# Taking the gathered rows ahead of the slab work instead of behind it, in one loop of VectorE

## The chip, the cores and the metric

The kernel runs on one core of one Trainium2 chip. The metric is the device time of one launch in microseconds. A profile of one execution was taken with the hardware profiler; the times beside it are plain runs of the same kernel.

## The reference, cut to what matters

Two layers of a decoder trunk over 512 tokens of width 1024. Each layer has a mixer (attention and a gated delta rule), then a PEER layer of 16384 experts, then a gated embedding. The change lies in the second half of the PEER layer:

```python
def peer(xn, wq, subkeys, u_tab, v_tab):     # u_tab, v_tab: 16384 x 1024
    ...
    idx = ...                                # 8 heads x 16 experts for each token
    gate = jax.nn.softmax(top_v, axis=-1)
    def block(args):
        xb, ib, gb = args
        h = jnp.einsum('md,med->me', xb, u_tab[ib])
        return jnp.einsum('me,med->md', gb * jax.nn.gelu(h, approximate=False), v_tab[ib])
```

## The kernel before, in words

**Two ways for two groups of tokens.** For the first 384 tokens nothing is gathered. The kernel multiplies them with all of u_tab, applies Gelu, multiplies with gates that are zero for the experts that were not chosen, and multiplies with all of v_tab. Both tables pass through as 128 slabs of 128 x 1024 each. For the last 128 tokens, one token per partition, the chosen rows are gathered: 128 rows of u_tab and then 128 of v_tab for each token, 512 KB per gather for all partitions together (128 x 1024 numbers).

**Exact float32 from a faster format.** Each slab `raw` is split: ScalarE writes `whi` (split_hi), VectorE `wlo = raw - whi` (split_lo, line 366), and TensorE multiplies three times (lines 369 to 371), 24 matmuls of 384 columns for a slab. A ring of four slots holds raw, whi and wlo (RING = 4), and the splits run three slabs ahead (AHEAD = 3). SyncE loads raw again as soon as split_lo is done with the slot.

**The value stretch.** It is the product with v_tab, 128 steps r, eight to a group (`eight_values`, one version for each engine), at the end of the PEER layer. In a step:
- ScalarE: split_hi of slab r+3, then w_high of r+2 (a copy of act_w that gives w_hi). In steps 1 and 5 of a group it also issues two loads, h_sb and g_sb (768 KB each, lines 771 and 773), the hidden values and gates of four later steps; two slots, read four steps later.
- VectorE: split_lo of slab r+3, then weigh of r+3 (act_w = h_sb x g_sb, line 1630), then w_low of r+2 (w_lo = act_w - w_hi, line 1635). Then, as long as gathered rows are left, `work`: one or two of them.
- TensorE: waits for w_lo and wlo of its step, then the 24 matmuls.

**The gathered rows.** GpSimd issues the gathers (line 515) in order into four buffers (GR = 4): gather n waits until row n-4 was used (gath_used). `dot` (line 1606) multiplies a row of u_tab with the token and sums it up; 48 of the 128 dots lie in the value stretch, in its first four groups, 12 to a group. Behind them VectorE clears acc, ScalarE applies Gelu, and the weights w_tok are made (lines 1685 to 1692). Then `add_row` (line 1669) adds w_tok times a row of v_tab to acc: 12 to a group over ten groups, then 8 in one group, then none in the last. With 12 to a group the steps take 1, 2, 1, 2, ... rows. Each waits for its gather's landing (gath_loaded).

In the stage ahead of the value stretch, the last 16 slabs of u_tab and two of the embedding are worked on; dots go with the first 16 of its 18 steps.

**Order.** Every engine runs its instructions in the order written. What orders the engines among each other is semaphores alone.

Of the kernel before, what the change touches and what calls it, by code (L numbers as in the profile page):

```python
# [73 lines left out]
GR = 4  # L74
# [46 lines left out]
def trunk(nc, x_t, p_t, slabs, u_rows, w_ba, subkeys, params, consts_d, out_t):  # L121
# [4 lines left out]
    with ExitStack() as ctx:  # L126
# [234 lines left out]
        def split_lo(dve, n, slot=None):  # L361
            k = n % RING if slot is None else slot
            dve.wait_ge(s_slab_hi, n + 1)
            if slot is not None or n >= RING:
                dve.wait_ge(s_used, n - RING + 1)
            nc.vector.tensor_tensor(wlo[k][:], raw[k][:], whi[k][:].bitcast(F32), ALU.subtract).then_inc(s_slab_lo, 1)  # L366
# [820 lines left out]
        def _(dve):  # L1187
# [3 lines left out]
            with dve.Fori(0, DEPTH) as layer:  # L1191
# [55 lines left out]
                for n in range(28):  # L1247
                    split_lo(dve, n + AHEAD)
                    if n < 12:

                        c = n
# [370 lines left out]
                def weigh(j, c, s, turn):  # L1622

                    dve.wait_ge(hg_loaded[s], turn * 32 + 32)
                    if not (isinstance(j, int) and j < 2):
                        dve.wait_ge(S["w_lo_ready"], j - 1)

                    def tokens(x):
                        return x.rearrange("p (s t) -> p s t", t=TG)
                    V.tensor_tensor(tokens(act_w[c % 2][:, 0:TD]), tokens(h_sb[s][:, c, :]), g_sb[s][:, :, c, :],  # L1630
                                    ALU.mult).then_inc(S["w_ready"], 1)

                def w_low(j, r):
                    dve.wait_ge(S["w_hi_ready"], j + 1)
                    V.tensor_tensor(w_lo[r % WR][:], act_w[r % 2][:, 0:TD], w_hi[r % WR][:].bitcast(F32),  # L1635
                                    ALU.subtract).then_inc(S["w_lo_ready"], 1)
# [35 lines left out]
                def eight_values(it, final, work=(), per=0, base=0):  # L1672

                    for r in range(8):
                        if not (final and r == 7):
                            split_lo(dve, it * 8 + (S_V + r + AHEAD), (S_V + r + AHEAD) % RING)
                        if not (final and r >= 5):
                            weigh(it * 8 + (r + 3), (r + 3) % VB, (r + 3) // VB % 2, it + (r + 3) // 8)
                        if not (final and r >= 6):
                            w_low(it * 8 + (r + 2), r + 2)  # L1680
                        for c in range(per * r // 8, per * (r + 1) // 8):
                            work(base + c, c % GR)
                with dve.Fori(0, V_DOTS) as it:
                    eight_values(it, False, dot, V_STEP, it * V_STEP + (DOT_GATE + DOT_TAIL))
                dve.wait_ge(S["gath_used"], P)
# [7 lines left out]
                with dve.Fori(V_DOTS, V_DOTS + V_ADDS) as it:  # L1693
                    eight_values(it, False, add_row, V_STEP, it * V_STEP - V_DOTS * V_STEP)
                for it in range(V_DOTS + V_ADDS, NKEYS // 8):
                    first = it == V_DOTS + V_ADDS
                    eight_values(it, it == NKEYS // 8 - 1, add_row, P - V_ADDS * V_STEP if first else 0, V_ADDS * V_STEP)
                    if first:
                        dve.wait_ge(S["gath_used"], N_GATH)
                        V.tensor_tensor(acc_sum[:], acc[0][:], acc[1][:], ALU.add).then_inc(S["acc_ready"], 1)  # L1700
# [118 lines left out]
```

## Time and profile before

| | |
|---|---|
| median of 3 runs | 4026.31 us |
| the runs | 4024.33, 4026.31, 4032.18 us |
| the profiled execution's own time | 4032.18 us |
| its span in the profile | 4030.4 us |
| busy: TensorE matmul, VectorE, ScalarE, GpSimd | 92%, 70%, 36%, 31% of the span |
| mean granted TensorE clock | 0.947 |
| moved by DMA | 814.31 MB, mean 202 GB/s |

The busy shares are averages over stages with different limits. The profile names instructions by their line in the kernel, so that the helper lines 366 (split_lo) and 369 to 371 (the three products) hold work of several stages; the tile names keep these apart. Where an engine stood idle, the profile gives what ended the wait.

### The profile page before, as it was taken

Reading aid. Unit: us, or ns where it says so; the run is one execution under the profiler, and the core shown is the slowest. Engines: PE = TensorE matmul, PEld = TensorE weight load, DVE = VectorE, ACT = ScalarE, POOL = GpSimd, SP = SyncE. Lnnn points to the kernel's source line nnn. Section 1 sums busy time; section 2 is a strip of 40 time slices with the busy share of each in tenths; the row PEclk is TensorE's granted clock in tenths of the full one; section 3 lists DMA queues with packets and bytes.
Section 4 is the critical chain, followed back from the end, with each engine's and each line's share of the span. In section 5 each row is a group of like instructions: output and inputs, shape, how many; then the busy total and the mean of one; then the engine's idle time right before and its main releaser. Section 6 shows DMA issues by size and latency. Waiting matters only on the chain.

```text
span 4030.4 us, 62652 instructions
## 1 busy us (share of the span) xinstructions
PE 3698.9 (92%) x21058; PEld 3479.6 (86%) x21058; DVE 2813.4 (70%) x5900; ACT 1460.2 (36%) x2136; POOL 1244.0 (31%) x1052
## 2 busy tenths in 40 slices
PE   7988889999998999999899888899999979989997
PEld 5877779999998998999778776799999979889996
DVE  6245446888886888888562544478898867788885
ACT  4321133334664333333333111233356643333333
POOL 0000000213775445544000000011247744466640
PEclk9988879999999999999999887899999999999998
DMA  3200014445888999999322000244468898999991
GB/s 131 74 11 1 1 42 146 145 152 199 305 295 313 325 374 369 367 367 363 99 79 74 1 1 1 69 141 151 150 220 302 300 320 316 355 349 361 374 371 69
DMA packets 340514, 814.31 MB, mean 202 GB/s; under 512 B 25328, under 2 KB 189424, under 8 KB 336752
## 3 DMA queue, kind: packets, MB, share of 16 engines
q1 hardware_dynamic: 92592, 339.05, 23.7%
q0 software_dynamic: 73728, 268.47, 17.8%
q10 hardware_dynamic: 174016, 204.50, 15.2%
q8 instruction: 102, 1.67, 0.2%
q14 instruction: 76, 0.62, 0.0%
HBM read 709.16 MB, written 102.76 MB: 201 GB/s over the span
## 4 chain that ended last, share of the span: by engine, by line
PE 62%; DMA 19%; DVE 12%; issue 4%; ACT 1%; ACTq 1%; DVEq 1%; POOL 1%; SPq 0%; POOLq 0%; PEldq 0%
PE bank L369 15%; PE bank L370 15%; PE bank L371 15%; DMA g_sb<-gates_dram 9%; DMA gath<-slabs,rows_of 8%; PE bank L1113 4%; PE bank L939 3%; PE bank L392 2%; PE bank L1032 1%; DVE wlo L366 1%; PE bank L416 1%; DVE acc L1669 1%; DMA gath<-u_rows,rows_of 1%; PE bank L1022 1%; PE bank L1069 1%
## 5 line engine op out<-in xcount | busy, mean ns | idle before, releaser
L366 DVE TENSOR_TENSOR wlo<-raw,whi 128x1024 fp32r<-128x1024 f32 x636 | 803.1, 1263 | 466.4 <-ACT whi L359 433.3
L369 PE MATMUL bank<-act_hi,whi 128*128 128x384 f32 (+1 forms) x3008 | 1083.1, 360 | 43.4 <-ACT hst L695 21.8
L370 PE MATMUL bank<-act_lo,whi 128*128 128x384 f32 (+1 forms) x3008 | 1068.9, 355 | 0.0
L371 PE MATMUL bank<-act_hi,wlo 128*128 128x384 f32 (+1 forms) x3008 | 1067.9, 355 | 0.0
L359 ACT ACTIVATE whi<-raw 128x1024 fp32r<-128x1024 f32 x636 | 674.5, 1061 | 461.1 <-PE bank L371 395.9
L369 PE MATMUL bank<-w_hi,whi 128*128 128x384 f32 x2048 | 701.2, 342 | 76.8 <-DVE w_lo L1635 76.7
L370 PE MATMUL bank<-w_lo,whi 128*128 128x384 f32 x2048 | 693.9, 339 | 0.0
L371 PE MATMUL bank<-w_hi,wlo 128*128 128x384 f32 x2048 | 693.4, 339 | 0.0
L507 POOL TENSOR_TENSOR onehot<-onehot,cidx 128x800 f32<-128x800 f32 x56 | 124.0, 2245 | 1819.5 <-DVEq L1521 1819.5
L369 PEld LDWEIGHTS bank<-act_hi,whi 128*128 128x128 f32 x3008 | 572.1, 190 | 91.4 <-ACT hst L695 22.4
L371 PEld LDWEIGHTS bank<-act_hi,wlo 128*128 128x128 f32 x3008 | 571.4, 190 | 39.6
L370 PEld LDWEIGHTS bank<-act_lo,whi 128*128 128x128 f32 x3008 | 572.6, 190 | 36.7
L515 POOL DMA_INDIRECT gath<-slabs,rows_of x256 | 451.0, 1762 | 345.2 <-DVE acc L1669 317.4
L515 POOL DMA_INDIRECT gath<-u_rows,rows_of x256 | 355.2, 1387 | 494.0 <-DVE gath L1606 379.0
L369 PEld LDWEIGHTS bank<-w_hi,whi 128*128 128x128 f32 x2048 | 391.3, 191 | 95.3 <-issue 90.2
L1669 DVE SCALAR_TENSOR_TENSOR acc<-gath,hi_spare,acc 128x1024 f32<-128x1024 f32 x256 | 324.3, 1279 | 112.7 <-DMA gath<-slabs,rows_of 110.9
L370 PEld LDWEIGHTS bank<-w_lo,whi 128*128 128x128 f32 x2048 | 391.6, 191 | 0.0
L371 PEld LDWEIGHTS bank<-w_hi,wlo 128*128 128x128 f32 x2048 | 391.5, 191 | 0.0
L695 ACT ACTIVATE hst<-bank 128x384 f32<-128x384 f32 x256 | 125.9, 492 | 625.7 <-PE bank L371 590.5
L1606 DVE SCALAR_TENSOR_TENSOR gath<-gath,lo_spare 128x1024 f32<-128x1024 f32 x256 | 308.3, 1217 | 29.5 <-DMA gath<-u_rows,rows_of 27.8
L782 ACT ACTIVATE w_hi<-act_w 128x384 fp32r<-128x384 f32 x256 | 133.5, 521 | 384.9 <-DVE act_w L1630 379.7
L531 POOL TENSOR_SCALAR hot<-consts,n_cols 128x128 f32<-128x128 f32 x288 | 226.7, 796 | 0.0
(287 smaller groups left out, 4070.7 us busy)
## 6 DMA issues: line engine op xcount, KB each, us to landing
raw<-slabs SPq DMA_DIRECT2D x636, 512.0 KB
hidden_dram<-hst ACTq DMA_DIRECT2D x256, 192.0 KB
gates_dram<-stage ACTq DMA_DIRECT2D x24, 2048.0 KB
h_sb<-hidden_dram ACTq DMA_DIRECT2D x64, 768.0 KB
g_sb<-gates_dram ACTq DMA_DIRECT2D x64, 768.0 KB
gath<-u_rows,rows_of POOLq DMA_INDIRECT x256
gath<-slabs,rows_of POOLq DMA_INDIRECT x256
res<-x_t SPq DMA_DIRECT2D x1, 2048.0 KB, 9.2
```

Of the source, the lines that this page charges most:

```text
L359: nc.scalar.activation(whi[k][:], raw[k][:], ACT.Copy).then_inc(s_slab_hi, 1)
L366: nc.vector.tensor_tensor(wlo[k][:], raw[k][:], whi[k][:].bitcast(F32), ALU.subtract).then_inc(s_slab_lo, 1)
L369: nc.tensor.matmul(out, a_hi, b_hi, start=first, stop=False)
L370: nc.tensor.matmul(out, a_hi, b_lo, start=False, stop=False)
L371: return nc.tensor.matmul(out, a_lo, b_hi, start=False, stop=last)
L515: nc.gpsimd.indirect_dma_start(gath[n % GR][:].rearrange("p k c -> p (k c)"), None, table, bass.IndirectOffsetOnAxis(ap=rows_of[:, n // P, ...
L531: last = nc.gpsimd.tensor_scalar(hot1[b % 2][:, tok, :], iota, n1_cols[b % 2][:, tok:tok + 1], None, ALU.is_equal)
L695: nc.scalar.activation(hst[k][:], bank[2 + k % 2][:, 0:TD], ACT.Gelu).then_inc(S["u_gelu"], 1)
L782: nc.scalar.activation(w_hi[r][:], act_w[r % 2][:, 0:TD], ACT.Copy).then_inc(S["w_hi_ready"], 1)
L1113: last = nc.tensor.matmul(heads(4 + i % 4)[:, s, :], hot1[b % 2][:, tok, :], hot2[b % 2][:, tok, :], start=True, stop=True)
L1606: V.scalar_tensor_tensor(gath[r][:], gath[r][:], 1.0, x_nat, ALU.mult, ALU.mult, accum_out=col).then_inc(S["gath_used"], 1)
L1669: V.scalar_tensor_tensor(acc[r % 2][:], gath[r][:], col, acc[r % 2][:], ALU.mult, ALU.add).then_inc(S["gath_used"], 1)
```

## The change

In VectorE's `eight_values`, the inner loop over `work` moves from the end of a step to its beginning. The gathered rows of a step are taken before split_lo, weigh and w_low of the same step instead of after them. This holds for all groups with rows, with dots and with added rows. The number of rows for each step, all instructions and all waits stay.

```diff
                 def eight_values(it, final, work=(), per=0, base=0):
 
                     for r in range(8):
+                        for c in range(per * r // 8, per * (r + 1) // 8):
+                            work(base + c, c % GR)
                         if not (final and r == 7):
                             split_lo(dve, it * 8 + (S_V + r + AHEAD), (S_V + r + AHEAD) % RING)
                         if not (final and r >= 5):
                             weigh(it * 8 + (r + 3), (r + 3) % VB, (r + 3) // VB % 2, it + (r + 3) // 8)
                         if not (final and r >= 6):
                             w_low(it * 8 + (r + 2), r + 2)
-                        for c in range(per * r // 8, per * (r + 1) // 8):
-                            work(base + c, c % GR)
```

## Rows read from the trace of the kernel before

**Rows 1.** The page's slices: busy tenths and GB/s in 40 equal slices of the span.
```profile
PE   7988889999998999999899888899999979989997
...
DVE  6245446888886888888562544478898867788885
...
DMA  3200014445888999999322000244468898999991
GB/s 131 74 11 1 1 42 146 145 152 199 305 295 313 325 374 369 367 367 363 99 79 74 1 1 1 69 141 151 150 220 302 300 320 316 355 349 361 374 371 69
```

**Rows 2.** Groups by line, shapes apart: count, busy us, mean ns, idle before, releaser.
```profile
L366 DVE TENSOR_TENSOR wlo<-raw,whi 128x1024 fp32r<-128x1024 f32 x636 | 803.1, 1263 | 466.4 <-ACT whi L359 433.3 <-DVE topi L1482 11.7 <-DVE topv L1478 9.1
L369 PE MATMUL bank<-w_hi,whi 128*128 128x384 f32 x2048 | 701.2, 342 | 76.8 <-DVE w_lo L1635 76.7
...
L1669 DVE SCALAR_TENSOR_TENSOR acc<-gath,hi_spare,acc 128x1024 f32<-128x1024 f32 x256 | 324.3, 1279 | 112.7 <-DMA gath<-slabs,rows_of 110.9 <-issue 1.5
...
L1630 DVE TENSOR_TENSOR act_w<-h_sb,g_sb 128x384 f32<-128x384 f32 x256 | 141.0, 551 | 44.7 <-DMA g_sb<-gates_dram 44.1
```

**Rows 3.** Windows: us, busy PE, PEld, DVE, ACT, POOL, PEclk, DMA share, GB/s.
```profile
1374.30:1500.80 126.50, 121.50 (x692) 119.38 (x691) 107.41 (x169) 43.87 (x57) 61.47 (x42) 1.00 1.03 377
1521.40:1893.00 371.60, 346.20 (x1923) 339.75 (x1923) 313.64 (x361) 126.37 (x160) 197.80 (x120) 0.98 1.00 365
3371.40:3507.40 136.00, 125.22 (x691) 124.03 (x690) 107.18 (x169) 42.46 (x57) 63.17 (x42) 0.95 0.98 350
3529.70:3901.00 371.30, 344.67 (x1921) 338.37 (x1921) 313.22 (x361) 126.63 (x160) 227.44 (x120) 0.98 1.00 365
1920.00:1950.00 30.00, 30.00 (x176) 29.90 (x175) 19.00 (x26) 10.57 (x15) 0.00 (x0) 1.00 0.37 129
```

**Rows 4.** ScalarE's queue in order of time: two issues of g_sb, layer 0.
```profile
1521.01 0.40 ACTq L773 DMA_DIRECT2D g_sb<-gates_dram  x1
...
1892.59 0.40 ACTq L773 DMA_DIRECT2D g_sb<-gates_dram  x1
```

**Rows 5.** VectorE in order of time, in a turn of layer 0: start, us.
```profile
1587.53 1.28 DVE L1669 SCALAR_TENSOR_TENSOR acc<-gath,hi_spare,acc 128x1024 f32<-128x1024 f32 x1 [0.70 <-DMA gath<-slabs,rows_of]
1590.21 1.28 DVE L1669 SCALAR_TENSOR_TENSOR acc<-gath,hi_spare,acc 128x1024 f32<-128x1024 f32 x1 [1.40 <-DMA gath<-slabs,rows_of]
1591.41 1.22 DVE L366 TENSOR_TENSOR wlo<-raw,whi 128x1024 fp32r<-128x1024 f32 x1
1592.55 0.55 DVE L1630 TENSOR_TENSOR act_w<-h_sb,g_sb 128x384 f32<-128x384 f32 x1
1593.02 0.55 DVE L1635 TENSOR_TENSOR w_lo<-act_w,w_hi 128x384 fp32r<-128x384 f32 x1
1593.49 1.28 DVE L1669 SCALAR_TENSOR_TENSOR acc<-gath,hi_spare,acc 128x1024 f32<-128x1024 f32 x1
1594.68 1.22 DVE L366 TENSOR_TENSOR wlo<-raw,whi 128x1024 fp32r<-128x1024 f32 x1
```

**Rows 6.** The chain of waits in two turns of layer 0: start, us.
```profile
1576.30 20.25 DMA g_sb<-gates_dram
...
1598.81 0.26 issue
1599.07 10.09 DMA gath<-slabs,rows_of
...
1614.19 11.13 DMA gath<-slabs,rows_of
```

**Rows 7.** VectorE and TensorE at the start and behind the dots, layer 0.
```profile
1371.05 1.23 DVE L366 TENSOR_TENSOR wlo<-raw,whi 128x1024 fp32r<-128x1024 f32 x1 [1.04 <-ACT whi L359]
...
1518.35 1.23 DVE L366 TENSOR_TENSOR wlo<-raw,whi 128x1024 fp32r<-128x1024 f32 x1 [0.38 <-ACT whi L359]
...
1520.64 0.68 PE L369 MATMUL bank<-w_hi,whi 128*128 128x384 f32 x1 [3.27 <-DVE w_lo L1635]
```

**Rows 8.** VectorE in the dots of layer 1: the longest wait there.
```profile
3398.13 0.56 DVE L1630 TENSOR_TENSOR act_w<-h_sb,g_sb 128x384 f32<-128x384 f32 x1 [7.39 <-DMA g_sb<-gates_dram]
```

## The prediction

> **What bounds the kernel now.** I read the page's slices first, then the groups of instructions by line, then the busy time of each engine in windows laid over the stretch that the diff touches, and last the instructions and the chain of waits inside one turn of that stretch.
>
> The slices [rows 1] show two alike halves, one per layer. In slices 15 to 19 and 35 to 39 TensorE and the DMA engines are at 9 tenths (TensorE once at 8), VectorE mostly at 8, with 349 to 374 GB/s. That is the value stretch, the only place where the diff acts: everything outside it is untouched, and only what happens in it can move the end. It is 128 steps per layer, one step per slab of peer_v.
>
> The groups [rows 2] give its durations. TensorE lost 76.7 us in the two layers waiting for w_lo from VectorE. VectorE for its part lost 110.9 us in front of add_row's multiply-add, waiting for the gathered row, and 44.1 us in front of weigh's product, waiting for g_sb. So the question is what sets the pace of the gathered rows and of the h_sb/g_sb loads.
>
> I write S for what one step asks of VectorE besides rows (split_lo, weigh, w_low) and a to f for the six gathered rows of a **turn** of four steps, which is also the distance of two h_sb/g_sb loads. V_STEP is 12 per eight steps, so the counts per step are 1, 2, 1, 2. The order before, read from the loop, is S0 a, S1 b c, S2 d, S3 e f. In the trace [rows 5] S takes 2.08 us (1591.41 to 1593.49) and an added row 1.19 us (1593.49 to 1594.68). A turn is 4 x 2.08 + 6 x 1.19 = 15.5 us of VectorE.
>
> TensorE alone needs 24 matmuls per step. Where nothing holds it back it does 176 in 30 us (the last window of [rows 3]), so 4.09 us per step and 16.4 us per turn.
>
> What the turn really takes: from one g_sb issue at 1521.01 to the twentieth after it at 1892.59 [rows 4] are 371.6 us, 18.58 us per turn. VectorE would be done in 15.5 and TensorE in 16.4; the granted clock of 0.98 there takes little from it. In the same window the DMA share is 1.00 at 365 GB/s. One turn moves four slabs and six rows of 512 KB each and 768 KB each of h_sb and g_sb, 6.82 MB, and 6.82 MB in 18.58 us is 367 GB/s. The same window of layer 1 takes 371.3 us, also 365 GB/s [rows 3]. There GpSimd was busy 227 us instead of 198, so the layers differ inside, and the length agrees within 0.1%. I read this as transfers setting the pace: the waits in front of the rows (e and f, 0.70 and 1.40 us in the turn of [rows 5]) are where the surplus of VectorE's time shows, 3.1 us per turn.
>
> **The change part by part.** It adds and removes no instruction and no semaphore. Each call of dot or add_row in eight_values moves from behind S to in front of it. The order of a turn becomes a S0, b c S1, d S2, e f S3. As the loop runs round, the cyclic order is the same kind of chain. What changes is that one row more (in front of even steps) or two more (odd steps) precede each S.
>
> *The pace of the turn.* The bytes stay, so a turn bound by transfers stays at 18.58 us: 0 change. I can bound that from both sides. Downward, the windows with dots run at 377 GB/s in layer 0 (the first window of [rows 3]); 6.82 MB at that pace is 18.08 us, 0.5 us less over 40 adding turns, -20 us. Upward, by the ring of gathers, below. I take 0, because two layers with different insides agree.
>
> The Trainium skill, page "DMA: Bandwidth & Descriptors", section "Where 436 GB/s comes from", puts the HBM side of one core near 358 GB/s and the SBUF side near 435. The 365 to 377 GB/s here lie by the lower figure. At 435 a turn would be an estimated 15.7 us and TensorE's 16.4 would bind, so by the upper figure there would be room of 2.2 us per turn; by the lower there is none.
>
> *The start.* Before, S0 of the stretch finds VectorE idle for 1.04 us, waiting for ScalarE's whi, which waits for TensorE [rows 7]. The first row now fills that gap: its slot is gathered already, since steps 16 and 17 of the stage before take no rows. It costs 1.19 - 1.04 = 0.15 us, which TensorE's lead hides. Without that cover it would be 1.2 us per layer.
>
> *The shift of the work.* Every S now has one or two rows in front of it that came after. TensorE's operands wait for S, so where transfers bind, TensorE is later by one row of 512 KB at 367 GB/s, 1.43 us. This would come back if the stretch ended bound by transfers. It does not: after 120 rows the last but one group of eight steps takes one row per step and the last none, and there TensorE is at 100% with the DMA share at 0.37 (the last window of [rows 3]). So I book +1.43 us per layer, from below 0 (the lead of TensorE hides it), from above two rows, 2.9 us.
>
> *Between dots and adds.* VectorE clears acc, waits for Gelu and then had 0.38 us of idle in front of S0, waiting for whi [rows 7]. The first add_row now fills this: -0.38 us per layer. Its row is there, since GpSimd issues the first three value rows as the last dots free their slots. ScalarE, which waits for tok_dots in front of its Gelu and its next split, gets it at the same point: the last two dots and S7 only swap. TensorE stood 3.27 us in front of the first w_lo behind this barrier [rows 7]; this stays.
>
> *What is queued behind the moved waits.* A late row now holds split_lo, weigh and w_low of its own step. Behind split_lo waits SP's queue (it reloads raw after slab_lo), behind weigh ScalarE's w_high and, at steps 1 and 5, the load of h_sb and g_sb, behind w_low TensorE. Before, the same late row held the same three of the next step. GpSimd's queue is only reached through gath_used and sees the same count per turn. A late g_sb, on the other hand, holds S1, and behind it stood b and c; now b and c are done before it and only d waits.
>
> *The sum.* 2 x (1.43 - 0.38) = +2.1 us. The profiled execution took 4032.18 us with a span of 4030.4, so it would go to 4034.3. It was the slowest of the three; on the median of 4026.31 the same sum gives 4028.4, rounded 4028.
>
> **The rivals.** A difference of 0.2%, 8 us, is about what a measurement of this kernel can tell from no change.
>
> *No change that can be told* (as above): 4028, with its own range 4020 to 4036. For it: equal length of 20 turns in both layers at a DMA share of 1.00. Against: 377 GB/s in another window shows that 365 is not a hard ceiling.
>
> *Faster: a late g_sb no longer stands in front of b and c.* The chain of waits runs g_sb 20.25 us, then a row's gather 10.09 us, then one of 11.13 us [rows 6]: the wait for g_sb delays b, whose gather is late for f. With b and c in front of S1 the two waits lie side by side. Also g_sb is needed 1.19 us later after its load (eight rows instead of seven lie between). The clearest place is the dots of layer 1: VectorE stood 7.39 us for g_sb [rows 8], and seven turns took 136.0 us against 126.5 in layer 0 [rows 3]. If that heals, -9.5 us, 4028 - 9.5 = 4019. If the adding turns also gain half of the bound of 20 us, 4009. Against it: with the row comes 512 KB more in front of the same g_sb, 1.43 us of transfer for 1.19 us of respite, and g_sb's waits in the adding turns are small. The same page of the Trainium skill, section "Queues, rings and completion order", says that a DMA engine serves its queues in turn, packet by packet; the 20 us of a load whose bytes alone would need 4 agree with it, and by this rule more rows in front means a later g_sb.
>
> *Slower: f has too short a window.* A ring of four lets row n's gather start when row n-4 is done. A row that is the second of a pair (c, f) has three rows and two S before it, 3 x 1.19 + 2 x 2.08 = 7.7 us; the others have 9.8. The slow gathers are those issued just behind the load of h_sb and g_sb, at the end of S0. Before, the first behind it was e's, issued after a, with 9.8 us; now it is f's, issued after b, with 7.7. With 0.26 us to the issue and 11.13 us to landing [rows 6] f waits 11.39 - 7.73 = 3.7 us; with 10.09 us it is 2.6. The turn has 3.1 us to give. So the upper row makes a turn 0.5 us longer, over 56 turns (48 dots and 120 rows by six are 28 per layer) +30 us, and the middle of both rows makes nothing. It decides from a landing time of 10.6 us on. I price it at 10.9 us: 0.3 x 56 = +17 us, 4028 + 17 = 4045. For it: it is a latency, which the share of 1.00 doesn't exclude. Against: it assumes that the gather takes as long with fewer rows queued ahead of it.
>
> **How the numbers follow.** No change 0.43, faster 0.29, slower 0.28. The likeliest gives 4028. The range takes in the faster case with half of its bound, 4009, and the slower at its price, 4045: 4009 to 4045, and leaves out the ends at -30 and +30 for about 2 in 10. The chances of faster and slower by over 0.2% are those of the cases: a healed layer 1 alone (4019 against 4026) lies just short of the line or on it, and some of the slower case also falls short, so 0.28, 0.45, 0.27.
>
> **What the profile of the changed kernel would show.** The distance of two g_sb issues over the 20 adding turns: 18.5 to 18.7 us if transfers bind, 18.1 or less if faster, 18.9 or more with f's wait near 3.7 us. The waits should gather on one row per turn (f) instead of e and f. The idle of 0.38 us in front of S0 behind the barrier, and that of 1.04 at the start, should be gone. In layer 1, the dots' seven turns tell whether the 136.0 us heal. TensorE's last value matmul should come about 1 us later per layer. The prediction is wrong if the DMA share falls below 0.97 in the adding turns (then latency binds), or if GB/s rises above 370.

## The result and the profile after

The changed kernel took 4088.94 us (median of 4 runs, 4076.26 to 4102.03), the kernel before 4025.32 us beside it (4 runs, 4008.54 to 4032.18). The ratio is 1.0152 with a 95% interval of 1.0114 to 1.0191: slower by 1.5%, clear of the interval. Forecast was no change, 4028 us, range 4009 to 4045. The forecast was wrong, and so was its range.

The profiled execution has a span of 4096.3 us against 4030.4, 65.9 us more. The slices of the page after, to compare with [rows 1]:

```profile
PE   7988789999997998898889888999999979898897
...
DMA  3200013446888999999322000244468889999991
GB/s 130 77 6 1 1 62 137 149 152 219 300 301 312 327 371 333 339 336 347 107 83 72 1 1 1 80 148 144 159 245 291 302 294 353 352 344 336 338 332 70
```

The change shows in slices 16 to 19 and 36 to 39: from 349 to 374 GB/s down to 332 to 347. Windows from one g_sb issue to the seventh (dots) or twentieth (adds) after it, as in [rows 3]; the columns are us, busy PE, PEld, DVE, ACT, POOL, granted clock, DMA share, GB/s:

```profile
1373.50:1504.40 130.90, 121.54 (x686) 119.87 (x685) 106.99 (x169) 43.61 (x57) 61.43 (x42) 0.97 1.01 368
1526.00:1929.10 403.10, 355.93 (x1909) 349.51 (x1909) 311.39 (x361) 123.33 (x160) 252.66 (x120) 0.94 0.94 338
3406.80:3541.70 134.90, 124.65 (x687) 123.41 (x686) 106.81 (x169) 43.42 (x58) 61.65 (x42) 0.95 1.00 362
3562.50:3966.10 403.60, 358.83 (x1917) 352.85 (x1916) 311.29 (x361) 123.18 (x160) 247.65 (x120) 0.93 0.93 338
```

The adding turns carry the loss: 403.1 - 371.6 = 31.5 us in layer 0 and 403.6 - 371.3 = 32.3 in layer 1, together 63.8 of the 65.9. A turn went from 18.58 to 20.15 us, with the DMA share down from 1.00 to 0.94. The dots changed by +4.4 and -1.1 us. VectorE is busy as long as before, GpSimd 20 to 55 us longer for the same 120 gathers. The granted clock fell as well, from 0.98 of the full level to 0.94 and 0.93. TensorE isn't what holds the turn, though: it is idle for 45 to 47 us of each window, where it had been for 25 to 27, so the lower clock goes with the loss; no run tests it by itself. By line, shapes apart, against [rows 2]:

```profile
L369 PE MATMUL bank<-w_hi,whi 128*128 128x384 f32 x2048 | 713.2, 348 | 116.6 <-DVE w_lo L1635 116.6
...
L515 POOL DMA_INDIRECT gath<-slabs,rows_of x256 | 529.5, 2068 | 332.9 <-DVE acc L1669 283.6 <-issue 37.5 <-DVE gath L1606 11.8
...
L1669 DVE SCALAR_TENSOR_TENSOR acc<-gath,hi_spare,acc 128x1024 f32<-128x1024 f32 x256 | 323.9, 1278 | 185.3 <-DMA gath<-slabs,rows_of 183.8 <-DVE hi_spare L1690 1.2
...
L1630 DVE TENSOR_TENSOR act_w<-h_sb,g_sb 128x384 f32<-128x384 f32 x256 | 140.6, 550 | 38.6 <-DMA g_sb<-gates_dram 38.4
```

The wait for gathered rows grew from 110.9 to 183.8 us and TensorE's wait for w_lo from 76.7 to 116.6. Within a turn, VectorE in order of time (start, us, and in brackets the idle before). The x2 row is b and c, then come d, e and, after the gap, f; the last line is the f of the next turn:

```profile
1647.86 2.47 DVE L1669 SCALAR_TENSOR_TENSOR acc<-gath,hi_spare,acc 128x1024 f32<-128x1024 f32 x2
...
1652.32 1.28 DVE L1669 SCALAR_TENSOR_TENSOR acc<-gath,hi_spare,acc 128x1024 f32<-128x1024 f32 x1
...
1655.59 1.27 DVE L1669 SCALAR_TENSOR_TENSOR acc<-gath,hi_spare,acc 128x1024 f32<-128x1024 f32 x1
1661.33 1.28 DVE L1669 SCALAR_TENSOR_TENSOR acc<-gath,hi_spare,acc 128x1024 f32<-128x1024 f32 x1 [4.46 <-DMA gath<-slabs,rows_of]
...
1681.75 1.28 DVE L1669 SCALAR_TENSOR_TENSOR acc<-gath,hi_spare,acc 128x1024 f32<-128x1024 f32 x1 [4.87 <-DMA gath<-slabs,rows_of]
```

One row per turn waits, and it is f, the second of a pair. Its gather is set off by b. On GpSimd, in the same turn, these are the issues set off by a, b, c and d:

```profile
1646.13 1.67 POOL L515 DMA_INDIRECT gath<-slabs,rows_of  x1 [1.59 <-DVE acc L1669]
1649.40 3.81 POOL L515 DMA_INDIRECT gath<-slabs,rows_of  x1 [1.60 <-DVE acc L1669]
1653.52 2.96 POOL L515 DMA_INDIRECT gath<-slabs,rows_of  x1 [0.30 <-issue]
1656.79 0.94 POOL L515 DMA_INDIRECT gath<-slabs,rows_of  x1 [0.30 <-issue]
```

The issue of f's gather takes 3.81 us, where GpSimd needs 0.94 while VectorE waits. Over the 40 turns it is that long 38 times. The chain of waits holds one gather per turn and nothing else of length, where [rows 6] had g_sb and two gathers:

```profile
1629.05 12.04 DMA gath<-slabs,rows_of
...
1649.14 0.26 issue
1649.40 11.70 DMA gath<-slabs,rows_of
...
1669.41 12.11 DMA gath<-slabs,rows_of
```

So the turn is a closed loop: b done, 0.26 us to the issue, the landing time L of f's gather counted from the start of its issue, then f, S3, a, S0, b on VectorE, 3 x 1.2 + 2 x 2.07 = 7.7 us. From b's end at 1649.14 to the next b's end, 0.26 us ahead of the issue at 1669.41, are 20.0 us; less L = 11.70 that leaves 8.3 with the small gaps: **turn = L + 8.3 us**. This is an account of a turn in which f waits and nothing between f and b does. It tells where the time goes; what makes L long is the question of the experiments.

### The profile page after: what moved, and what is told of

It is laid out like the page before. It is cut to its first block, busy times and chain, and to the rows that moved or that the text cites. A ratio compares the mean times of both kernels' runs of the same rounds, so it can differ in the third digit from the quotient of the medians.

```text
span 4096.3 us, 62652 instructions
## 1 busy us (share of the span) xinstructions
PE 3718.9 (91%) x21058; PEld 3505.6 (86%) x21058; DVE 2807.6 (69%) x5900; ACT 1453.6 (35%) x2136; POOL 1319.3 (32%) x1052
## 4 chain that ended last, share of the span: by engine, by line
PE 63%; DMA 16%; DVE 13%; issue 4%; DVEq 1%; ACT 1%; POOL 1%; ACTq 1%; SPq 0%; POOLq 0%; PEldq 0%
PE bank L369 16%; PE bank L370 16%; PE bank L371 15%; DMA gath<-slabs,rows_of 11%; PE bank L1113 4%; DMA g_sb<-gates_dram 3%; PE bank L939 3%; DMA gath<-u_rows,rows_of 2%; PE bank L392 1%; PE bank L1032 1%; DVE acc L1669 1%; PE bank L416 1%; DVE wlo L366 1%; DVE act_w L1630 1%; DVE w_lo L1635 1%
## 5 line engine op out<-in xcount | busy, mean ns | idle before, releaser
L369 PE MATMUL bank<-w_hi,whi 128*128 128x384 f32 x2048 | 713.2, 348 | 116.6 <-DVE w_lo L1635 116.6
L370 PE MATMUL bank<-w_lo,whi 128*128 128x384 f32 x2048 | 705.2, 344 | 0.0
L371 PE MATMUL bank<-w_hi,wlo 128*128 128x384 f32 x2048 | 704.3, 344 | 0.0
L515 POOL DMA_INDIRECT gath<-slabs,rows_of x256 | 529.5, 2068 | 332.9 <-DVE acc L1669 283.6
L369 PEld LDWEIGHTS bank<-w_hi,whi 128*128 128x128 f32 x2048 | 401.0, 196 | 133.4 <-issue 119.6
L1669 DVE SCALAR_TENSOR_TENSOR acc<-gath,hi_spare,acc 128x1024 f32<-128x1024 f32 x256 | 323.9, 1278 | 185.3 <-DMA gath<-slabs,rows_of 183.8
L370 PEld LDWEIGHTS bank<-w_lo,whi 128*128 128x128 f32 x2048 | 400.7, 196 | 0.0
L371 PEld LDWEIGHTS bank<-w_hi,wlo 128*128 128x128 f32 x2048 | 400.0, 195 | 0.0
```

What stands on the lines that cost most here:

```text
L369: nc.tensor.matmul(out, a_hi, b_hi, start=first, stop=False)
L370: nc.tensor.matmul(out, a_hi, b_lo, start=False, stop=False)
L371: return nc.tensor.matmul(out, a_lo, b_hi, start=False, stop=last)
L515: nc.gpsimd.indirect_dma_start(gath[n % GR][:].rearrange("p k c -> p (k c)"), None, table, bass.IndirectOffsetOnAxis(ap=rows_of[:, n // P, ...
L1669: V.scalar_tensor_tensor(acc[r % 2][:], gath[r][:], col, acc[r % 2][:], ALU.mult, ALU.add).then_inc(S["gath_used"], 1)
```

## The experiments

Three theories stood from the first of these runs on. **A**: the h_sb/g_sb load stands right in front of the gather with the short window (the slower rival). **B**: the rows in front of S take TensorE's lead, whatever the load. **C**: the long issue on GpSimd makes f late, and the load has no part in it. The table holds every kernel: ratio to the kernel before on the same chip with its interval, us per adding turn (20 turns from g_sb issue to g_sb issue, mean of both layers), and of f, or of the row with the same place behind the load (named behind the kernel), the mean issue, the median L and the mean wait over 36 turns. A dash stands where the row that waits is another. Turns come from one profiled execution each; 0.1 us in a turn is 4 us. The kernel before took 4029 to 4061 us (medians) beside these kernels, but its only trace is of an execution of 4032 us. So a ratio and a turn in one line have different bases: b_counts is 62 us slower by its turns and 34 by its ratio, b_g1_h2 4 us faster by its turns and 56 by its ratio.

| kernel | ratio | turn | issue | L | wait |
|---|---|---|---|---|---|
| before | 1 | 18.57 | 2.58 | 10.1 | 1.63 |
| changed | 1.0152 | 20.17 | 3.73 | 11.7 | 4.66 |
| after_again | 1.012 [1.008, 1.016] | 20.16 | 3.73 | 11.9 | 4.65 |
| a_load_late | 1.015 [1.008, 1.022] | 19.65 | – | – | – |
| b_load_late | 1.010 [1.006, 1.015] | 20.10 | 3.32 | 11.5 | 4.23 |
| a_counts (a) | 0.999 [0.996, 1.003] | 19.08 | 2.09 | 11.0 | 1.74 |
| b_counts (e) | 1.008 [1.006, 1.011] | 20.12 | 3.81 | 11.7 | 4.51 |
| dots_ahead | 4031.31 us, one run | 18.84 | 3.50 | 10.1 | 1.70 |
| a_noload | 3921.99 us, one run | – | 2.88 | 7.9 | 0.47 |
| b_noload | 3921.63 us, one run | – | 2.96 | 7.9 | 0.52 |
| a_ring6 | 1.018 [1.014, 1.022] | 20.08 | – | – | – |
| b_ring6 | 1.012 [1.008, 1.016] | 19.87 | – | – | – |
| b_g1_h2 | 0.986 [0.980, 0.993] | 18.47 | 3.72 | 10.1 | 2.57 |
| a_g1_h2 | 0.999 [0.996, 1.002] | 19.23 | 3.72 | 10.9 | 3.32 |
| b_ring6_g1_h2 | 1.007 [1.003, 1.010] | 19.69 | – | – | – |
| b_spread | 0.998 [0.995, 1.001] | 18.31 | – | – | – |
| a_pause | 4013.33 us, one run | 18.25 | 1.53 | 9.2 | 0.45 |
| a_pause3 | 0.996 [0.993, 0.999] | 18.17 | 1.44 | 8.6 | 0.34 |
| a_pause_e | 1.011 [1.006, 1.016] | 19.95 | 3.73 | 11.5 | 3.51 |
| b_spread_g1_h2 | 0.988 [0.982, 0.994] | 18.13 | – | – | – |

A name with a_ starts from the changed kernel, one with b_ from the kernel before.

**The load moved by one step.** ScalarE, in both kernels:

```diff
-                        if r % VB == 1 and not final:
+                        if r % VB == 2 and not final:
                             load_hg(it * 2 + (2 + r // VB), r // VB)
```

> The kernel before, with the two loads issued one step later in the same way. (A) Load and window: the load now falls just ahead of b, so the first gather behind it is the one for f with its short window, as in the changed kernel: turns of about 20 us, 4085 in total, although the rows stand behind the slab work. (B) Lead: 4026, as before. (C) Issue time: 4026, as before.

> The changed kernel, with ScalarE's two loads (h_sb, g_sb) issued one step later, in steps 2 and 6 of a group instead of 1 and 5. Three theories of why a turn of the adding steps went from 18.58 to 20.15 us. (A) Load and window: the first gather issued behind the load is slow, and in the changed order it is the one for f, the row with the short window of 7.7 us. With the load behind S1 the first gather behind it is the one that d's use sets off, for the b of the next turn, with 9.8 us: turns back to 18.6 us, about 4028 in total. (B) Lead: rows ahead of the slab work make TensorE's operands late, whatever the load does: 4089 stays. (C) Issue time: GpSimd's issue of the gather for f takes 3.8 us in this order, the load has no part: 4089 stays, f's wait stays at 4.5 us.

In the order before the late load gives the turn of the changed kernel, 20.10 us: the new order isn't needed for the loss, and B and C, which both forecast 4026, are wrong here. In the new order it should have cured it, and did not: 4102.95 us. Between 1540 and 1890 us the wait for gathered rows halved (40.5 against 79.3 us), but 26.8 us of waits for g_sb, whose load now had one step less, took their place, and the seven turns of dots took 140.9 and 141.8 us against 126.5 and 136.0. Theory A had the place right and not the outcome.

**The counts turned round.** Rows 2, 1, 2, 1 per step instead of 1, 2, 1, 2:

```diff
-                        for c in range(per * r // 8, per * (r + 1) // 8):
+                        for c in range((per * r + 7) // 8, (per * (r + 1) + 7) // 8):
```

> The changed kernel, with the rows per step 2, 1, 2, 1 instead of 1, 2, 1, 2. The cyclic order becomes S0, one row, S1, two rows, S2, one row, S3, two rows, which is the cyclic order of the kernel before; only the start of the stretch differs by two rows. (A) Load and window: turns of 18.6 us, 4028. (B) Lead: one row more stands ahead of each even step than in the changed kernel: 4089 or more. (C) Issue time: the issue times fall as before, 4028.

> The kernel before, with the rows per step 2, 1, 2, 1. The rows stay behind the slab work, and the cyclic order is that of the changed kernel: S0, two rows, S1, one row. (A) Load and window: turns of 20.1 us, 4087. (B) Lead: 4026. (C) Issue time: 4087, as A; this run and the one before tell A and C from B, the two with a later load tell A from C.

In the changed kernel the first gather behind the load is then one with the window of 9.8 us, in the kernel before one with 7.7. Their roles swap: 0.999 and 1.008. Theory B falls, since a_counts keeps one or two rows in front of every S. Its groups by line, 1540 to 1890 us:

```profile
L1669 DVE SCALAR_TENSOR_TENSOR acc<-gath,hi_spare,acc 128x1024 f32<-128x1024 f32 x109 | 138.2, 1282 | 66.9 <-DMA gath<-slabs,rows_of 62.3 <-issue 4.5
```

Waits of 62.3 us remain against 54.8 before and 79.3 after in the same window, and the turn is 19.08 us: the swap undoes two thirds of the loss per turn. Its dots are 7 us longer than before in layer 0 and 9 us shorter in layer 1.

**The changed kernel once more.**

> The changed kernel itself, beside the others on this chip, where the kernel before takes about 4061 us instead of 4026. (A), the load of h_sb and g_sb ahead of the gather with the short window, and (C), GpSimd's issue time, both expect turns of 20.1 us here too and a ratio of 1.010 to 1.015 to the kernel before.

It gives 1.012, with turns of 20.16 us, beside a kernel before that took 4029 us there and not the 4061 of the text.

**Only the dots moved.** `eight_values` gets `ahead=True` for the four groups with dots, and the loop stays behind S elsewhere.

> Only the dots stand ahead of the slab work; the added rows stay behind it. Seven turns of dots took 126.4 and 135.8 us before and 130.9 and 134.8 with the change, twenty adding turns 371.6 and 403.0. If the adding turns carry the loss, they are back at 370 to 380 us here and the whole kernel is within 10 us of the kernel before; if the phase that the dots leave behind carries it on, they stay near 400.

The adding turns stay near those before, 18.84 us. So the loss comes from add_row in front of S.

**No load.** Both kernels without the h_sb/g_sb loads of the stretch; the values for the first 384 tokens then use stale data and are others, the rest is computed as before.

```diff
-                        if r % VB == 1 and not final:
-                            load_hg(it * 2 + (2 + r // VB), r // VB)
```

> The changed kernel without the loads of h_sb and g_sb in the value stretch: only the first two are made, and weigh reads these again, so the values of the first 384 tokens are other ones; arithmetic and order stay. (A) With nothing in front of f's gather it lands within 8 us of its issue, f waits less than 1 us and the turn goes to TensorE's 16.4 to 17 us (20 turns 330 to 340 us). (C) Issue time: f's gather still takes 3.8 us to issue and holds f by 2 us or more, and the turn stays above 17.5 us.

> The kernel before without the loads of h_sb and g_sb in the value stretch (weigh reads the first two again, so the values of the first 384 tokens are other ones). With the changed order this gave 3921.99 us. If the load is what makes the order of rows matter, the two orders are now alike within 0.3%, 3915 to 3930 us, and a turn takes TensorE's 16.5 to 16.8 us. If the order costs something by itself, this one is 20 us or more faster than the changed one.

Both take 3922 us. The windows of the two, the a_ kernel first:

```profile
1540.00:1890.00 350.00, 349.01 (x1993) 344.37 (x1992) 315.10 (x367) 130.20 (x166) 220.84 (x111) 1.00 0.83 293
```

```profile
1540.00:1890.00 350.00, 349.32 (x2003) 346.45 (x2002) 318.59 (x371) 131.85 (x168) 229.53 (x114) 1.00 0.86 300
```

TensorE is busy for 349 of 350 us in both orders. With the load gone, L is 7.9 us and the loop L + 8.3 = 16.2, and TensorE binds: at 349 us for 1993 matmuls the 96 of a turn take 16.8. So the load is a necessary part, and C in its first form, which wanted a turn above 17.5 us, is wrong. GpSimd's long issue is still there (3.8 us in 26 and 25 of 40 turns) and costs 0.5 us of wait. The two runs also take 1.57 of 6.82 MB off each turn, so they don't tell the load's place from its bytes; the runs with the later load do that.

**Six buffers for the added rows instead of four** (slots 4 and 5 in memory that is free in this stage; `(n - P) % GV` with GV = 6 for the slot, gathers wait for row n-6).

> The changed kernel with six buffers for the gathered rows of v_tab instead of four (the dots keep four). A gather may start when the row six before it was used, a whole turn: its window is 5 rows and 4 times the slab work, 14.3 us, for every row. (A) Window: a landing after 12 us no longer holds anyone, VectorE's 80 us of waits in front of added rows go to below 15, the order of rows stops to matter, and the turn falls to what transfers or TensorE set, 17.5 to 18.2 us: adding turns 350 to 364 us per layer, total 40 to 60 us under the kernel before. (T) If transfers alone set the turn at 18.58 us, as the prediction had it, 371 us per layer and the time of the kernel before.

> The kernel before with six buffers for the gathered rows of v_tab. (A) Window: the same time as the changed kernel with six buffers within 0.3%, 17.5 to 18.2 us a turn, 1% to 1.5% faster than the kernel before. (T) Transfers alone: no change, 371 us of adding turns.

The groups of b_ring6, 1540 to 1890 us (its line 1681 is add_row, 1640 is weigh):

```profile
L1681 DVE SCALAR_TENSOR_TENSOR acc<-gath,hi_spare,acc 128x1024 f32<-128x1024 f32 x105 | 131.7, 1279 | 7.8 <-DMA gath<-slabs,rows_of 7.7
L1640 DVE TENSOR_TENSOR act_w<-h_sb,g_sb 128x384 f32<-128x384 f32 x70 | 38.6, 552 | 70.1 <-DMA g_sb<-gates_dram 70.1
```

The windows are no longer short and the rows hardly wait, 7.7 us, but VectorE waits 70.1 us for g_sb, against 1.6 before. With more gathers allowed in flight the load is late. b_ring6 is 1.2% slower than the kernel before; a_ring6 with 1.018 can't be told from the changed kernel's 1.012 on the same chip. The cure that theory A promised fails, and so does the other forecast, that transfers alone keep the turn at 18.58 us.

**The load in two halves**, g_sb in step 1 and h_sb in step 2 (load_hg takes a `part`):

```diff
                         if r % VB == 1 and not final:
-                            load_hg(it * 2 + (2 + r // VB), r // VB)
+                            load_hg(it * 2 + (2 + r // VB), r // VB, "g")
+                        if r % VB == 2 and not final:
+                            load_hg(it * 2 + (2 + r // VB), r // VB, "h")
```

> The kernel before, with g_sb (the slow one, 512-byte pieces) loaded first and alone in step 1 and h_sb one step later. The two halves of what stands in front of the gathers come apart. If the size of the load in front of a gather sets its wait, e waits less, but f's gather now meets h_sb: about the same turn, 18.3 to 18.8 us, ratio 0.996 to 1.004. If g_sb's head start lets it land before its use where it was late, the dots of layer 1 lose their waits, 5 us.

> The changed order, with g_sb loaded in step 1 and h_sb in step 2. If what delays f's gather is the amount of load put in front of it at once, half of it is gone: f's wait falls from 4.5 us to about 2.5 and the turn from 20.1 to about 18.5 us, total 4010 to 4030. If the order of rows costs something else, it stays above 4070.

> Six buffers for the gathered rows of v_tab, g_sb loaded in step 1 and h_sb in step 2. With six buffers and both loads in step 1, VectorE waited 70 us for g_sb in 350 us. If a deep stream of gathers starves the load, the waits for the later of the two stay above 30 us and the total above 4050. If it was the queueing of g_sb behind h_sb, they vanish: 17.5 to 18.2 us a turn, 3980 to 4000.

Half the burst ahead of the gather takes L from 11.7 to 10.9 us in the new order and the turn to 19.23, which is 10.9 + 8.3 = 19.2: half-way between the two outcomes that were forecast (18.5 and no change). The order before has a ratio of 0.986, better than the 0.996 to 1.004 forecast. Its trace shows little of that: turns 0.1 us shorter (4 us in all) and dots 6 us shorter. The rest lies in what the kernel before did in the runs beside it, 4054 us, of which there is no trace. With six buffers the wait only changes its name: 76.6 us for h_sb in the same window.

**A row between split_lo and weigh.** The first row of a step, `rows[:1]`, goes between the two, the second stays behind w_low. In b_spread for all rows, in b_spread_g1_h2 for added rows alone and with the load in halves.

> The kernel before, with the first row of each step between split_lo and weigh and the second, in odd steps, behind w_low. No row then has a window shorter than 3.6 + 5.1 = 8.7 us, where c and f had 7.7, and the pair b c is split up. If the shortest window behind the load sets the turn, it falls below 18.58 us towards 18.1, 0 to 20 us faster. If transfers set it, no change. A late row now also holds weigh of its own step, and with it the next load.

> A candidate faster than both kernels: g_sb in step 1 and h_sb in step 2, and in the adding turns alone the first row between split_lo and weigh. The spread rows gave 368.3 and 364.0 us for twenty adding turns but 137 and 139 for seven turns of dots; with the separated load the dots took 126.6 and 129.4. If both gains add up: adding turns 362 to 368, dots 127, total 4000 to 4010. If the spread rows' waits for g_sb (33 us) remain, no better than 4012.

b_spread's adding turns are faster (18.31 us), its dots slower (137 and 139 us): no change in sum. Limited to added rows and with the halved load it takes 4005.57 us, 0.988, beside b_g1_h2 (4012.17 us, 0.986) the fastest of the study and below both kernels. A window of its layer 0, where a turn takes 17.7 us:

```profile
1540.00:1890.00 350.00, 336.91 (x1895) 331.95 (x1895) 306.71 (x355) 124.28 (x158) 187.34 (x117) 0.99 1.04 383
```

383 GB/s is 5% above the 365 that the prediction took for the bound. In layer 1 of this kernel the turn takes 18.5 us and the rate is 365.

**A pause for GpSimd.** VectorE clears 128x1024 numbers that nobody reads, 0.9 us, once per adding turn: in a_pause and a_pause3 behind b c, while GpSimd issues f's gather; in a_pause_e in front of e f. Either place lies inside f's window and makes it 8.6 us.

```diff
                         for c in range(per * r // 8, per * (r + 1) // 8):
                             work(base + c, c % GR)
+                        if work is add_row and per == V_STEP and r % 4 == 1:
+                            V.memset(hi_spare[:, 4:6, :], 0.0)
```

> The changed kernel with a memset of 0.9 us on VectorE between rows b c and S1 of every adding turn, where GpSimd issues f's gather. (C) Issue time: the memset reads no tile, the issue gets through in it, its 3.8 us fall to 2 or less, the gather lands 2 us sooner and a turn drops to 18.2 to 18.8 us. (A) Load in front of a short window: the issue may be shorter, f's gather lands as late as before because the load stands in front of it, the memset disappears in f's wait, and the turn stays at 20.0 to 20.3 us.

> The changed kernel with a clear of 128x1024 (0.9 us, one output, no two inputs) on VectorE between rows b c and S1 of every adding turn, now timed in three rounds. If the long issue of f's gather (3.7 to 3.8 us behind a chain of VectorE's two-input operations) is what makes the short window fail (theory C), the gap shortens the issue again: 1.5 to 2.2 us, adding turns 18.2 to 18.5 us, ratio to the kernel before 0.988 to 1.000. If the single run of it (4013.33 us) was an accident of its chip, the ratio is 1.010 to 1.020 like the changed kernel's.

> The same clear in the same turn, but in front of rows e f instead of behind rows b c. It gives f the same longer window (7.7 + 0.9 = 8.6 us) and shifts the phases of the turn by as much, but does not lie beside the issue of f's gather. Theory C: the issue stays at 3.7 us or so, f's wait falls only by what the pause itself takes, the adding turn stays at 19.8 to 20.3 us, ratio 1.010 to 1.020. The rival (it was the longer window or the shifted phases, not the issue): turns of 18.2 to 18.6 us and a ratio of 0.99 to 1.00 as with the other place.

0.9 us of useless work in the right place takes 2 us off each turn: 18.17 us, ratio 0.996, where the same work in the other place leaves 19.95 us and 1.011. These two were timed beside each other: 4015.72 and 4078.40 us. GpSimd and then VectorE in a turn of a_pause3, where b ends at 1648.74 and the last row is e and f without a wait:

```profile
1649.00 1.74 POOL L515 DMA_INDIRECT gath<-slabs,rows_of  x1 [0.65 <-DVE acc L1669]
```

```profile
1650.09 0.91 DVE L1678 MEMSET hi_spare<- 128x1024 f32 x1 [0.16 <-issue]
...
1657.97 2.47 DVE L1669 SCALAR_TENSOR_TENSOR acc<-gath,hi_spare,acc 128x1024 f32<-128x1024 f32 x2
```

The same in a_pause_e:

```profile
1647.41 3.81 POOL L515 DMA_INDIRECT gath<-slabs,rows_of  x1 [1.59 <-DVE acc L1669]
```

```profile
1653.84 0.91 DVE L1676 MEMSET hi_spare<- 128x1024 f32 x1 [0.16 <-issue]
1654.68 1.16 DVE L1669 SCALAR_TENSOR_TENSOR acc<-gath,hi_spare,acc 128x1024 f32<-128x1024 f32 x1
1659.44 1.28 DVE L1669 SCALAR_TENSOR_TENSOR acc<-gath,hi_spare,acc 128x1024 f32<-128x1024 f32 x1 [3.61 <-DMA gath<-slabs,rows_of]
```

The issue is 1.74 us beside the pause and 3.81 without it; it is long in none of 40 turns of a_pause3 and in 38 of a_pause_e. Neither the longer window nor a shift of the turn by 0.9 us explains the gain, since a_pause_e has both. A, which here forecast that the turn stays at 20.0 to 20.3 us, is wrong as the whole cause. What holds is A and C together: the turn is lost where the load and a long issue fall on the gather with the short window.

**What makes an issue long stays open.** In the kernel before f's gather has the same rows and the same S beside it, and its issue is sometimes short and sometimes long. Two turns of layer 0, b and c on VectorE (x2) and GpSimd's issues; the one at 1595.04 is e's gather, set off by a:

```profile
1579.02 2.47 DVE L1669 SCALAR_TENSOR_TENSOR acc<-gath,hi_spare,acc 128x1024 f32<-128x1024 f32 x2
1580.57 1.74 POOL L515 DMA_INDIRECT gath<-slabs,rows_of  x1 [1.60 <-DVE acc L1669]
...
1595.04 1.68 POOL L515 DMA_INDIRECT gath<-slabs,rows_of  x1 [1.59 <-DVE acc L1669]
1597.51 2.48 DVE L1669 SCALAR_TENSOR_TENSOR acc<-gath,hi_spare,acc 128x1024 f32<-128x1024 f32 x2
1599.07 3.81 POOL L515 DMA_INDIRECT gath<-slabs,rows_of  x1 [2.35 <-DVE acc L1669]
```

It is long in 5 of 20 turns of layer 0 and in 13 of 20 of layer 1, in the changed kernel in 19 of 20 of each. In the kernel before a turn with a long one takes 18.9 us and one with a short one 18.4, so there it costs 0.5 us, without the load right in front of it. In the dots, which have pairs too, no issue takes more than 1.74 us in either kernel.

The Trainium skill, page "SBUF — State Buffer", section "SBUF: two separate sides", says that VectorE and GpSimd share a pair of ports as an exclusive lock, which a VectorE operation with two SBUF inputs takes only against a GpSimd operation that reads SBUF. The trace agrees in part: 0.94 us while VectorE waits, 1.74 beside the clear, which has no input, 3.81 in the midst of rows and S. That the same surroundings also give 1.74 doesn't follow from it, and the lock itself no row shows.

## Why the prediction was wrong

**The step that failed is "The pace of the turn".** It took the DMA share of 1.00 and the equal length of two layers as a turn bound by bytes, and put 0. The turn rose by 1.57 us, 40 times, 63 us. The unchanged bytes went through at 338 GB/s in the changed kernel, at 373 in the one with the pause and at 383 in layer 0 of the best. Where the turn goes is the loop through f: L + 8.3 us. It fits the changed kernel (11.7 + 8.3 = 20.0 against 20.17), a_pause_e (19.8 against 19.95), b_counts (20.0 against 20.12) and a_g1_h2 (19.2 against 19.23). It also gives the kernel before: there b, f, S0, a, S1 and again b close a loop with the same work, and 10.1 + 8.3 = 18.4 against 18.57. Two layers of equal length in the same loop don't tell bytes from latency. The 358 GB/s that the prediction set beside its 365 were no bound either; the last section comes back to this figure.

**The bound from above was there, and too small.** The slower rival named the place (one wait per turn, on f), the cause (the gather right behind the load with a window of 7.7 us) and the point from which it decides, 10.6 us of landing. The first two are in the rows after, and L lies above the third. Its price was +17 us, and +30 with the upper landing, where it came to +63. The mis-sized term is L: taken at 10.9 us from the two landings of [rows 6], measured 11.7 at the median and 11.85 by the loop. Because the loop is closed, each tenth of L beyond the slack costs 4 us over 40 turns. The two landings it was taken from were of different kinds. The 10.09 us are f's gather: its issue is a long one of 3.81 us, but it is the second behind the load. The 11.13 us are e's: it is the first behind the load, but its issue takes 1.68 us. In the changed order f's gather has both. The prediction had no term for the issue, though GpSimd's 227 against 198 us in [rows 3] showed that issues vary: the 30 us are eight long issues more and the longer ones right behind them. It had also counted 56 turns, and the dots bring almost nothing: GpSimd's issues take 1.5 us on average there (61.4 us for 42).

How the 11.7 us of L are made up, from the table: the issue is 3.7. Landing behind the issue takes 5.0 us without the load (7.9 - 2.9), 7.2 with half of it (10.9 - 3.7) and 8.0 with all of it. Taking the load away takes 3.8 us off L (11.7 to 7.9), keeping the issue short 3.1 (11.7 to 8.6).

**The faster rival.** In the adding turns the waits for g_sb did go away (in the window 1540 to 1890 from 1.6 us to none), but they were small, and nothing followed. In the dots of layer 1 seven turns took 134.9 us against 136.0, so the 9.5 us did not heal, and those of layer 0 took 4.4 us more.

**The terms at the edges.** The idle of 1.04 us in front of the first S is gone, as said. The 0.38 us behind the dots is gone too, but the row now placed there waits 0.62 us for w_tok itself, so nothing is won. TensorE's wait of 3.27 us there, which was to stay, is absent in layer 0 after, and 1.82 in layer 1. Each of these is under 4 us, beside 32 per layer.

**What the prediction said would show it.** A turn of 18.9 us or more, waits on one row instead of e and f, and a DMA share below 0.97 were named as signs of the slower case. 20.15, f alone, and 0.94 and 0.93 are what came.

**What stays open.** That an issue takes 3.81 us beside operations beside which it also takes 1.74 was not followed up, and so it isn't known why the changed order makes nearly all of them long. The clear behind b c also moves S1 to f by 0.9 us against the load, which the clear in front of e f does for e and f alone; no run keeps these two apart. Nor is it shown why a_load_late and the kernels with six buffers lose their time where they do in terms of single transfers; their waits for g_sb are seen, not the order in which the packets are served.

## What to carry to other kernels

A DMA share of 1.00 isn't a proof that bytes bind; kernels here ran at 1.03 and 1.04 with 373 and 383 GB/s. Before putting 0 for a moved step, write down each closed loop of the buffer ring (buffer free, issue, landing, work until the same buffer is free again) and compare it with the turn. In such a loop a landing time counts with its issue, and both depend on what stands beside them: keep a burst of other loads and a long issue away from the buffer with the shortest window. Deepening the ring isn't a free cure: here the waits moved from the rows to the other load. Splitting the burst took 0.9 us off a turn in the new order.

## What the runs showed of the hardware

An indirect gather's issue on GpSimd takes 0.94 us while VectorE waits and 1.68 when it starts behind a single row with S. Behind the first of two added rows it takes 1.74 or 3.81 us beside the same operations: 3.81 in 38 of 40 turns of the changed kernel, in 18 of 40 of the kernel before. With a clear of 0.9 us behind the two rows it is never long.

A load of 1.5 MB, issued in two halves 1.5 and 1.0 us ahead of a gather of 512 KB, makes that gather land 3 us later behind its issue (8.0 against 5.0 us). With six gathers allowed in flight instead of four, VectorE waits 6 to 10 us for the load in about every second turn (8 waits in 350 us).

One core moved 383 GB/s over 350 us. The Trainium skill, page "DMA: Bandwidth & Descriptors", section "Where 436 GB/s comes from", puts the HBM side at about 358, a stack's 716 GB/s divided by two cores; this kernel runs on one core, and the measurement lies above that share.
